# First block: two mixers' columns projected first, with their small products between the remaining projections

## What was changed

The order of the twelve column groups becomes b (3, 4, 5), d (9, 10, 11), a (0, 1, 2), c (6, 7, 8), with other PSUM banks. The "dt" products are issued one by one inside the fourth projection. The scores of b are issued after the sixth projection, the transposes of b's values after the seventh, those of d's values and the step sums after the eighth, the scores of d after the tenth. VectorE's masking, maximum and softplus, and ScalarE's log(1+exp) move to places between the splits of the projections; behind the projections, the mixers' VectorE and ScalarE instructions are reordered against the splits and gate copies, with splits ahead counted absolutely (`..._split_to`). The gate projections are issued one place later or earlier among the remaining products.

```diff
+PROJECT_ORDER = (3, 4, 5, 9, 10, 11, 0, 1, 2, 6, 7, 8)
...
-    out = [columns_of(w_in, j * BW + (COL_D - COL_DT if j >= 9 else 0)) for j in range(12)]
+    out = [columns_of(w_in, j * BW + (COL_D - COL_DT if j >= 9 else 0)) for j in PROJECT_ORDER]
...
-def tensor_features(k, pe, bank):
+def tensor_features(k, pe, bank, with_steps=False):
...
+            if with_steps:
+                step = pe.matmul(k.ps[:, 6, c * NH:(c + 1) * NH], k.xt[:, i, c * P:(c + 1) * P], k.param("w_dt", i * NH, NH),
+                                 start=i == 0, stop=i == KD - 1)
...
 def u_bank(j):
-    return (j + 4) % 6
+    return (4, 5, 0, 1, 2, 3, 4, 3, 4, 3, 4, 3)[j]
...
     for j in range(12):
-        if j >= NRAW:
-            pe.wait_ge(sem["u_copied"], j - NRAW + 1)
...
+        if j > 5:
+            last_in_bank = max(i for i in range(j) if u_bank(i) == u_bank(j))
+            pe.wait_ge(sem["u_copied"], last_in_bank + 1)
...
-            tensor_features(k, pe, u_bank(j))
+            tensor_features(k, pe, u_bank(j), j == 3)
...
+        if j == 5:
+            pe.wait_ge(sem["u_copied"], 5)
+            tensor_sb_scores(k, pe)
+        if j == 6:
+            pe.wait_ge(sem["step_logits"], 1)
+            tensor_turn(k, pe, 6, 10).then_inc(sem["values_turned"], 1)
+        if j == 7:
...
+            tensor_turn(k, pe, 7, 22).then_inc(sem["values_turned"], 1)
+            tensor_step_sums(k, pe)
+        if j == 9:
+            pe.wait_ge(sem["before_ready"], 1)
+            pe.wait_ge(sem["values_copied"], 2)
+            tensor_moba_scores(k, pe)
...
 def tensor_mixers(k, pe):
...
-    pe.wait_ge(sem["steps_ready"], 1)
-    pe.wait_ge(sem["u_copied"], 12)
...
-    tensor_gate(k, pe, 0)
-    tensor_gate(k, pe, 1)
-
     pe.wait_ge(sem["sb_softplus"], 1)
...
     mm.then_inc(sem["sb_summed"], 1)
-    tensor_gate(k, pe, 2)
-    tensor_gate(k, pe, 3)
+    tensor_gate(k, pe, 0)
+    tensor_gate(k, pe, 1)
...
     mm.then_inc(sem["moba_turned"], 1)
+    tensor_gate(k, pe, 2)
     pe.wait_ge(sem["sb_weights"], 1)
     tensor_weighted(k, pe, 0, k.zb, k.vb).then_inc(sem["sb_mixed"], 1)
-    tensor_gate(k, pe, 4)
+    tensor_gate(k, pe, 3)
     pe.wait_ge(sem["moba_copied"], 1)
     tensor_weighted(k, pe, 3, k.pd, k.vd).then_inc(sem["moba_mixed"], 1)
+    tensor_gate(k, pe, 4)
...
     mm.then_inc(sem["ssm_running"], 1)
+    tensor_gate(k, pe, 5)
     pe.wait_ge(sem["xbc_silu"], 1)
...
     tensor_turn(k, pe, 5, 14).then_inc(sem["ssm_turned"], 1)
-    tensor_gate(k, pe, 5)
     tensor_gate(k, pe, 6)
...
 (vector_start)
     for j in range(12):
+        what = PROJECT_ORDER[j]
         dve.wait_ge(sem["slab_used"], PROJECT + j + 1)
...
+        if j == 6:
...
+            dve.scalar_tensor_tensor(wide(zb, 0, NH), wide(banks(k, 0), 0, NH), HD ** -0.5, over_heads(strict_wide), ALU.mult, ALU.add)
...
+        if j == 10:
+            dve.wait_ge(sem["moba_scored"], 1)
...
+            order.done(dve.scalar_tensor_tensor(wide(zd, 0, NH), wide(banks(k, 5), 0, NH), HD ** -0.5, over_heads(causal_wide),
+                                                ALU.mult, ALU.add))
+        vector_split_to(k, dve, j + 3)
-        vector_split_to(k, dve, min(j + 5, 13))
+        if j == 8:
+            dve.wait_ge(sem["sb_log"], 1)
+            dve.scalar_tensor_tensor(sb[:, :], zb[:, :], 0.0, sb[:, :], ALU.max, ALU.add).then_inc(sem["sb_softplus"], 1)
+        if j == 10:
...
+            dve.tensor_scalar(top, top, -1.0, None, ALU.mult).then_inc(sem["moba_top"], 1)
```

More of the change, by code:

```diff
@@ L476, in tensor_features @@
                                  k.ht_hi[:, i, :], k.ht_lo[:, i, :], i == 0, i == KD - 1)
+            if with_steps:
+                step = pe.matmul(k.ps[:, 6, c * NH:(c + 1) * NH], k.xt[:, i, c * P:(c + 1) * P], k.param("w_dt", i * NH, NH),
+                                 start=i == 0, stop=i == KD - 1)
+    if with_steps:
+        step.then_inc(k.sem["steps_projected"], 1)
     mm.then_inc(k.sem["slab_used"], 1)
@@ L559, in tensor_start @@
     for j in range(12):
-        if j >= NRAW:
-            pe.wait_ge(sem["u_copied"], j - NRAW + 1)
+        if j == 3:
+            pe.wait_ge(sem["w_dt_scaled"], 1)
+            pe.wait_ge(sem["x_copied"], 4)
+        if j > 5:
+            last_in_bank = max(i for i in range(j) if u_bank(i) == u_bank(j))
+            pe.wait_ge(sem["u_copied"], last_in_bank + 1)
         if j == 0:
@@ new lines, in tensor_start @@
+        if j == 6:
+            pe.wait_ge(sem["step_logits"], 1)
+            tensor_turn(k, pe, 6, 10).then_inc(sem["values_turned"], 1)
+        if j == 7:
+            pe.wait_ge(sem["features_root"], 1)
+            pe.wait_ge(sem["rows_root"], 1)
+            pe.wait_ge(sem["u_copied"], 6)
+            tensor_turn(k, pe, 7, 22).then_inc(sem["values_turned"], 1)
[4 more added lines that the diff above has]
+            tensor_moba_scores(k, pe)
@@ new lines, in tensor_step_sums, with tensor_sb_scores @@
+def tensor_step_sums(k, pe):
+    sem, ps, step = k.sem, k.ps, k.small[:, 32:40]
+    pe.wait_ge(sem["steps_ready"], 1)
+    pe.matmul(ps[:, 5, 0:4], k.const("prefix"), step[:, 0:4], start=True, stop=True)
+    pe.matmul(ps[:, 5, 4:8], k.const("ones"), step[:, 0:4], start=True, stop=False)
+    pe.matmul(ps[:, 5, 4:8], k.const("prefix"), step[:, 4:8], start=False, stop=True).then_inc(sem["steps_summed"], 1)
+def tensor_sb_scores(k, pe):
+    u, order = k.u, k.tensor_order
+    for h in (0, 2, 1, 3):
+        if h == 1:
+            order.wait(order.done(mm))
+        r = slice(h % 2 * HD, h % 2 * HD + HD)
+        q, key = u[r, 6 + h // 2, :], u[r, 8 + h // 2, :]
+        pe.matmul(wide(banks(k, 0), h), key[:, 0:P], q, start=True, stop=True)
+        mm = pe.matmul(tail(banks(k, 0), h), key[:, P:S], q[:, P:S], start=True, stop=True)
+    mm.then_inc(k.sem["sb_scored"], 1)
@@ L578, in tensor_turn, with tensor_moba_scores @@
+def tensor_moba_scores(k, pe):
+    u, order = k.u, k.tensor_order
+    for h in (0, 2, 1, 3):
+        if h == 1:
+            order.wait(order.done(mm))
+        r = slice(h % 2 * HD, h % 2 * HD + HD)
+        q, key = u[r, 18 + h // 2, :], u[r, 20 + h // 2, :]
+        pe.matmul(tail(banks(k, 5), h), q[:, 0:P], key[:, 0:P], start=True, stop=True)
+        mm = pe.matmul(wide(banks(k, 5), h), q[:, P:S], key, start=True, stop=True)
+    mm.then_inc(k.sem["moba_scored"], 1)
 def tensor_turn(k, pe, bank, chunks):
@@ L603, in tensor_gate @@
     else:
-        pe.wait_ge(k.sem["values_copied"], n + 1)
+        pe.wait_ge(k.sem["moba_top"], 1)
     tensor_features(k, pe, 6 + n % 2)
@@ L628, in tensor_mixers @@
 def tensor_mixers(k, pe):
-    sem, ps, u, order = k.sem, k.ps, k.u, k.tensor_order
-    step = k.small[:, 32:40]
-    pe.wait_ge(sem["steps_ready"], 1)
-    pe.wait_ge(sem["u_copied"], 12)
[L634 to L656, removed]
-    tensor_gate(k, pe, 0)
-    tensor_gate(k, pe, 1)
+    sem, ps, u = k.sem, k.ps, k.u
     pe.wait_ge(sem["sb_softplus"], 1)
@@ L665, in tensor_mixers @@
     mm.then_inc(sem["sb_summed"], 1)
-    tensor_gate(k, pe, 2)
-    tensor_gate(k, pe, 3)
+    tensor_gate(k, pe, 0)
+    tensor_gate(k, pe, 1)
     pe.wait_ge(sem["moba_weights"], 1)
+    pe.wait_ge(sem["u_copied"], 12)
     for h in range(NH):
@@ L1171, in scalar_start @@
     scalar_root_rows(k, act, 1, k.ps[:, 7, 0:TT], k.eps)
-    scalar_split_to(k, act, 13)
+    scalar_split_to(k, act, 6)
     order, small = k.scalar_order, k.small
@@ L1182, in scalar_start, with values @@
     act.activation(scratch, scratch, ACT.Ln, bias=1.0).then_inc(sem["steps_log"], 1)
+    def values(bank, out):
+        act.wait_ge(sem["values_turned"], bank - 5)
+        act.activation(out[:, :, :], k.ps[:, bank, :].rearrange("p (t f) -> p t f", t=TT), ACT.Copy).then_inc(sem["values_copied"], 1)
+    scalar_split_to(k, act, 9)
+    values(6, k.vb)
+    act.wait_ge(sem["sb_masked"], 1)
+    order.done(act.activation(k.sb[:, :], k.zb[:, :], ACT.Abs))
+    order.wait()
+    order.done(act.activation(k.sb[:, :], k.sb[:, :], ACT.Exp, scale=-1.0))
+    order.wait()
+    act.activation(k.sb[:, :], k.sb[:, :], ACT.Ln, bias=1.0).then_inc(sem["sb_log"], 1)
+    scalar_split_to(k, act, 10)
+    values(7, k.vd)
+    scalar_split_to(k, act, 14)
 def scalar_gate(k, act, n):
@@ L1199, in scalar_mixers @@
     sem, ps, u, order = k.sem, k.ps, k.u, k.scalar_order
[L1200 to L1216, removed]
     top, total = k.small[:, 0:8], k.small[:, 8:16]
@@ L1226, in scalar_mixers @@
     act.activation(k.zb[:, :], k.zb[:, :], ACT.Exp).then_inc(sem["sb_weights"], 1)
-    scalar_split(k, act)
+    act.wait_ge(sem["u_copied"], 12)
     act.activation(k.xbc_padded[:, :, 3:S + 3], u[:, 14:18, :], ACT.Copy).then_inc(sem["xbc_copied"], 1)
-    scalar_split(k, act)
-    scalar_gate(k, act, 2)
+    scalar_split_to(k, act, 15)
+    scalar_gate(k, act, 0)
+    act.wait_ge(sem["ya_ready"], 1)
+    scalar_y(k, act, 0, u[:, 0:2, :])
+    scalar_split_to(k, act, 16)
+    act.wait_ge(sem["y_lo"], 1)
+    scalar_gate(k, act, 1)
```

(138 more changed lines are left out.)

## What the kernel has to compute

```python
def hybrid_layer(x, norm1_g, w_in, ...):
    h = rmsnorm(x, norm1_g)
    u = h @ w_in
    u_a, u_b, u_c, u_d, u_g = jnp.split(u, IN_SPLITS, axis=-1)
    y_a = short_conv_mixer(u_a, conv_a_w)                 # column groups 0, 1, 2
    q_b, k_b, v_b = ...u_b...                             # column groups 3, 4, 5
    y_b = stick_breaking_attention(q_b, k_b, v_b)
    y_c = mamba2_mixer(u_c, ...)                          # column groups 6, 7, 8 and 4 "dt" columns
    q_d, k_d, v_d = ...u_d...                             # column groups 9, 10, 11
    y_d = moba_attention(q_d, k_d, v_d)
    gates = jax.nn.sigmoid(u_g.reshape(bsz, seq, N_BRANCH, D_MODEL))   # 16 more column groups
    merged = sum of gates[:, :, i] * (branches[i] @ w_branch[i])
    x = x + merged @ w_o
    ...
```

## Baseline

| | |
|---|---|
| median of 3 runs | 1924.11 us (1923.38 to 1929.6) |
| profiled execution, its own time | 1922.69 us |
| its span | 1921.4 us |
| TensorE matmul busy | 1897.7 us, 99% of the span |
| VectorE busy | 1463.5 us, 76% |
| ScalarE busy | 1155.6 us, 60% |
| granted TensorE clock, mean | 0.991 of full speed |
| share of the ending chain on TensorE | 91% |

### Profiler output for the unedited kernel

The page is one execution under the profiler, slowest core; times in us unless marked ns, Lnnn a source line. Parts: engine busy times, 40 slices in busy tenths (PEclk is TensorE's granted clock), DMA queues, the critical chain, the costliest instruction groups (busy, mean ns, idle before and its releaser), DMA issues.

```text
span 1921.4 us, 26000 instructions
## 1 busy us (share of the span) xinstructions
PE 1897.7 (99%) x11040; PEld 1663.6 (87%) x11040; DVE 1463.5 (76%) x1170; ACT 1155.6 (60%) x940; POOL 23.6 (1%) x19
## 2 busy tenths in 40 slices
PE   9999999999999999999999999999999999999998
PEld 7999998899997998989888888888888888888886
DVE  5485876756765777643688889889898898888986
ACT  4364555545443455443677777777777777777775
POOL 0011100000000000000000000000000000000000
PEclk9989999999999999999999999999999999999999
DMA  8523565555553555542499999999999999999994
GB/s 309 176 89 132 176 214 195 181 188 181 172 179 110 165 194 188 188 165 87 164 369 369 371 338 349 381 368 360 350 347 369 373 358 350 343 368 375 366 370 162
DMA packets 257643, 503.84 MB, mean 262 GB/s; under 512 B 7744, under 2 KB 97984, under 8 KB 257520
## 3 DMA queue, kind: packets, MB, share of 16 engines
q1 hardware_dynamic: 256880, 499.41, 72.5%
q0 software_dynamic: 496, 2.56, 0.4%
q10 hardware_dynamic: 144, 0.12, 0.0%
HBM read 501.01 MB, written 1.05 MB: 261 GB/s over the span
## 4 chain that ended last, share of the span: by engine, by line
PE 91%; DVE 4%; ACT 2%; issue 2%; DMA 0%; SPq 0%; ACTq 0%; DVEq 0%
PE ps L961 10%; PE ps L963 10%; PE ps L962 10%; PE ps L447 8%; PE ps L449 8%; PE ps L448 8%; PE ps L490 6%; PE ps L984 5%; PE ps L982 5%; PE ps L983 5%; PE ps L492 3%; DVE w_lo L1543 2%; ACT w_hi L1105 1%; PE ps L971 1%; PE ps L507 1%
## 5 line engine op out<-in xcount | busy, mean ns | idle before, releaser
L1543 DVE TENSOR_TENSOR w_lo<-raw,w_hi 128x2048 fp32r<-128x2048 f32 x474 | 1085.8, 2296 | 321.8 <-ACT w_hi L1105 320.4
L1105 ACT ACTIVATE w_hi<-raw 128x2048 fp32r<-128x2048 f32 x474 | 907.3, 1916 | 534.3 <-PE ps L449 201.1
L961 PE MATMUL ps<-w_hi,xg_hi 128*128 128x512 f32 x896 | 354.0, 395 | 2.8 <-DVE w_lo L1543 2.8
L963 PE MATMUL ps<-w_hi,xg_lo 128*128 128x512 f32 x896 | 349.4, 390 | 0.0
L962 PE MATMUL ps<-w_lo,xg_hi 128*128 128x512 f32 x896 | 349.0, 390 | 0.0
L447 PE MATMUL ps<-ht,w_hi 128*128 128x256 f32 x768 | 221.2, 288 | 0.0
L448 PE MATMUL ps<-ht,w_hi 128*128 128x256 f32 x768 | 218.9, 285 | 0.0
L449 PE MATMUL ps<-ht,w_lo 128*128 128x256 f32 x768 | 218.9, 285 | 0.0
L961 PEld LDWEIGHTS ps<-w_hi,xg_hi 128*128 128x128 f32 x896 | 168.3, 188 | 39.7 <-issue 6.7
L490 PE MATMUL ps<-ht,w_hi 128*128 128x512 f32 x576 | 200.5, 392 | 0.1
L963 PEld LDWEIGHTS ps<-w_hi,xg_lo 128*128 128x128 f32 x896 | 168.2, 188 | 35.8
(11 more groups left out here) (365 smaller groups left out, 2444.5 us busy)
## 6 DMA issues: line engine op xcount, KB each, us to landing
raw<-in_moe_w_gate SPq DMA_DIRECT2D x112, 1024.0 KB, 6.2
raw<-in_moe_w_up SPq DMA_DIRECT2D x112, 1024.0 KB, 6.6
raw<-in_moe_w_down SPq DMA_DIRECT2D x112, 1024.0 KB, 6.3
raw<-in_w_in SPq DMA_DIRECT2D x28, 1024.0 KB, 5.2
raw<-in_ret_w_in SPq DMA_DIRECT2D x24, 1024.0 KB, 5.0
raw<-in_w_gate_up SPq DMA_DIRECT2D x22, 1024.0 KB, 4.9
raw<-in_w_down SPq DMA_DIRECT2D x11, 1024.0 KB, 4.8
raw<-in_dense_w_gate SPq DMA_DIRECT2D x11, 1024.0 KB, 4.9
```

The lines of the kernel that those rows point to most:

```text
L961: pe.matmul(k.ps[:, bank, :], x_hi[:, i, own], hi[:, c, :], start=i == 0, stop=False)
L963: mm = pe.matmul(k.ps[:, bank, :], x_lo[:, i, own], hi[:, c, :], start=False, stop=i == KD - 1)
L1105: act.activation(k.hi_slab(n), k.raw_slab(n), ACT.Copy).then_inc(k.sem["split_hi"], 1)
L1543: dve.tensor_tensor(k.lo_slab(n), k.raw_slab(n), k.hi_slab(n).bitcast(F32), ALU.subtract).then_inc(k.sem["split_lo"], 1)
```

## Measured

The kernel now needs 0.55% less time.

The median fell from 1925.09 us (1920.62 to 1930.76) to 1915.79 us (1912.68 to 1917.88); the ratio is 0.9945 with a 95% interval of 0.993 to 0.9961, so between 0.39% and 0.70% less time, or 7.5 to 13.5 us (the ratio is estimated from the runs and is not the quotient of the two medians). The profiled execution after took 1916.19 us, its span is 1914.9 us.

A forecast was written before the change was run, and what follows sets the result against it. The prediction took TensorE, almost never idle but partly at its lower clock, as the bound. It summed 5.5 us of clock, 2 us of waits and 0.5 us of hidden dt products to 8 us: 1916 us, between 1909 and 1922.

The forecast's parts named there:

- The half clock as a loss of 7.7 us by itself: TensorE, 4 us behind the dt products and 12 us behind the first scores: slow clock costs about 1.7 + 6 = 7.7 us.
- The waits as 2.5 us: TensorE waits 1.1 us for VectorE's step values and 1.4 us for a low part of y; 2 of 2.5 us regained.
- 5.5 of 7.7 us of clock regained: Around the small products: 5.5 us of clock return; blocks of scores may still be followed by a few slow microseconds.
- 0.5 us of dt products hidden: The 3.47 us of dt products go between wide matmuls, which hides 0.5 us of them.
- The rival, slower by splits that come late: VectorE's inserted work delays splits, TensorE waits for low parts, clock falls: 1935 us; chance 0.07 of slower by over 0.3%.
- Everything behind is only shifted: What follows the first block is shifted in time, not changed.

## Review

### Why the prediction was right in its number, and only partly in its reason

**What caused the gain.** Up to the end of d's scores, at 104.04 us before, TensorE itself set the time, and what it lost there counted in full: 6.1 us at half clock (1.7 us behind the dt products, 4.4 us in the step sums, scores and transposes) and a wait of 1.1 us for the step values. From there the path left TensorE for a chain of VectorE and ScalarE work (masking, maximum, short convolution, softplus, exponentials, the Mamba-2 convolution, with weight splits between) that took 40.4 us until the low part of the second y. TensorE's own losses beside it, 2.4 us at half clock and a wait of 1.4 us at its end, were hidden in it. In the trace before and in three variants that left this work in its order the chain took 40.2 to 40.4 us, whether TensorE ran at half or at full clock beside it. The change took away both: the products lie between projections, with TensorE at full clock from 33 to 175 us and idle for 0.1 us there, and part of the chain's work starts earlier and in another order, so that TensorE never waits for its end. From 33 us to the bank clears that end the changed part TensorE lost some 13.5 us before (8.5 us to the clock, 5.0 us idle) and 4.2 us after (1.7 us and 2.5 us), and those bank clears start 9.03 us earlier (240.81 to 231.78 us). The medians differ by 9.3 us. What let the clock fall among the small products before, and so what exactly keeps it up now, stays open.

**The half clock as a loss of 7.7 us by itself: right ahead of d's scores, wrong behind them.** The prediction took 16 us at 0.50 to 0.57 of the clock and booked half of the time lost as gained by whatever ends it. Ahead of the end of d's scores that holds: with the dt products alone moved and the idle microsecond ahead of the step sums filled, 1.7 us of clock were regained and the end of the changed part came 1.62 us earlier (with the dt products alone moved it came 2.0 us later in one execution, as the clock then fell from the first score of b on); and with 17 useless matmuls added to the kernel before, and nothing moved, the mixers' products up to there took 4.3 us less. Behind them it fails. In that second run the clock was 1.00 over the long one of the two stretches, and still the end of the changed part came 0.58 us later, not earlier; the total was the same (ratio 0.9996). Part of this is the price of the useless matmuls ahead of d's scores. The rest is that the 2.4 us behind d's scores cost nothing, as TensorE would have waited for VectorE anyway, and a TensorE that comes earlier to that wait waits longer (2.3 us instead of 1.4 us) and pays 1.7 us of half clock behind it. The Trainium skill, "TensorE: Matmul & The Clock Gate", section "HAM oscillation — how this bites in real kernels", counts the penalty of the low clock as half of the time spent in it. This case agrees where TensorE sets the time (ahead of d's scores, and at the new wait below); beside the chain the measurement decides against it.

**The waits as 2.5 us: one of the two mis-read.** Both went, as forecast. The 1.1 us ahead of the step sums lay on the path. But the 1.4 us wait was the visible end of a 40.4 us chain, and the prediction priced it as 1.4 us. The chain of waits had VectorE and ScalarE rows from 104 to 144 us, and that said who sets the time there, while the busy share of TensorE said 100%. So the clock behind d's scores and this wait could not be added to the rest: neither comes back unless the chain leaves the path.

**5.5 of 7.7 us of clock regained: too cautious in place, near in the sum by luck.** The prediction held 2.2 us back for slow microseconds behind each block of scores. There were none. With b's scores, the transposes and the step sums in one run of 4.7 us the clock stayed at 1.00 too, so the cut into single blocks was not what kept it. Nor were two waits counted that also went (1.2 us for ScalarE, 0.4 us for a split). What was given back lay elsewhere and was not foreseen: TensorE now reaches the first gated sum before ScalarE has the first sigmoid, waits 2.4 us, where it had waited 0.7 us, and then runs 3.6 us at half clock. That these 3.4 us lost lie near what was held back without need is luck. With one split of ScalarE moved behind the sigmoids this came back almost whole: the end of the changed part came another 3.63 us earlier, and the median was 1912.17 us.

**0.5 us of dt products hidden: about 0.1 us.** The run of them took 3.47 us before; the fourth projection grew from 5.76 to 9.1 us. What moving them was worth is the clock behind them, 1.7 us.

**The rival, slower by splits that come late: did not happen.** No wait for a low part of a weight slab is among those from 33 us to the end of the changed part after.

**Everything behind is only shifted: it fits the medians, not the profiled execution.** In the trace after, the routing stage spent longer at half clock than in the trace before and took back 2.7 us. That stage's granted clock scatters from trace to trace (0.66 to 0.86 from 900 to 925 us in eight traces), and no kernel of this study changes that stage.

**Which part of the change did it.** With d's scores, masking and maximum put back behind all projections the gain shrank by 1.2 us of 9.0 us, with one wait of 1.3 us. So the early scores of d are a small part. In that run the way from VectorE's start on d's scores to the low part of the second y took 30.3 us, not 40.4 us, so the new order of VectorE's and ScalarE's work shortens the detour by some 10 us. How this divides between the early work on b and the order behind the projections, and how much of the gain is the regained clock alone, was not tried apart.

### What to carry to other kernels

Where the chain of waits leaves an engine that looks 100% busy, time the detour from where it leaves to where it returns: if that length stays fixed, the detour sets the time, and a slow clock or extra work beside it is free up to the wait at its end, while time lost ahead of where the detour leaves counts in full. Price a wait by the chain that ends in it, not by its own length, and don't add the clock's loss beside that chain to it. When a chain is taken off the path, look for the next point where the faster engine arrives too early; here it cost 3.4 us, and moving one split gained 3.63 us.

### What the runs showed of the hardware

Single waits of TensorE of 2.0 us (the low part of y with the dt products alone moved), 2.3 us (the same low part with the useless matmuls) and 2.4 us (the first gated sum after) were each followed by about 3.5 us at half clock, 1.7 us lost; single waits of 1.2, 1.3 and 1.4 us were not. But the clock also fell with no wait ahead: behind 3.47 us of 4-column products before, and inside the scores of b with the idle microsecond ahead of them filled. In that last case the step sums, b's scores, the transposes and d's scores ran one behind another, and the low stretch lasted from about 94 to 107 us, some 5 us into the dense projections; with 12 more bf16 matmuls of zeros laid between the same products the clock stayed at 1.00. What in those products lets it fall was not settled.
